# Value slabs ahead of query and key slabs, rotary halves from a raw copy on SyncE's queue, and values centered by token

## The chip, the cores and the metric

The kernel runs on one NeuronCore of a Trainium2 chip. The metric is the time of one execution in microseconds (us); the median of three runs before the change is 1317.97 us (1314.72 to 1320.16).

## The reference, cut to what matters

Two transformer-like layers follow each other on a sequence of 512 tokens and 1024 channels. The change touches the start of the first one, its retention mixer: eight heads of 64 channels, with rotary positions, a decayed causal mask and a normalization over each head's 64 channels.

```
h = rmsnorm(x, norm_mix)                       # x * rsqrt(mean(x^2) + eps) * gain
p = h @ w_in
q, k, v, g = split(p[..., :2048], 4)           # 512 channels each
q = rope(q); k = rope(k) * 64 ** -0.5
y[i] = sum_{j <= i} (q[i] . k[j]) * decay[i - j] * v[j]
mu = mean(y, head); var = mean((y - mu)^2, head)
y_ret = silu(g) * ((y - mu) * rsqrt(var + eps) * w + b)

rope(x1, x2) = (x1 * cos - x2 * sin, x2 * cos + x1 * sin)   # halves of 32 channels of a head
```

The rest of the first layer (an RWKV mixer whose projections share the input h, a cross-attention, an MLP) and the whole second layer are left as they are.

## The kernel before, in words

All work is float32. The weights come as 189 slabs of 128 x 1024 values (512 KB). A slab is loaded on SyncE's DMA queue into one of four buffers `w_raw`. ScalarE rounds it to `w_hi` (`split_hi`), GpSimd writes what is left to `w_lo` (`w_raw - w_hi`), and TensorE multiplies in three terms: high by high, low by high, high by low. So each slab is 24 matmuls with 512 columns. Each engine has its own program, written out by hand; semaphores such as `slab_done`, `w_hi_ready`, `w_lo_ready` and `tile_taken` order them. SyncE loads slab s once slab s-4 is done. ScalarE rounds slab s+2 once slab s is done.

An ordinary slab holds 128 output channels and all eight blocks of 128 input channels; its result is one PSUM bank [128 channels, 512 tokens], bank 0 or 1 in turn, and VectorE has to take it (`tile_taken`) before the slab after the next starts (`begin`). A wide slab (`wide`) holds 512 output channels and two of the eight input blocks, and four of them add up in four PSUM banks, with tokens on the partitions. The values of the retention are such: slabs 8 to 11.

The order of slabs before: 0 to 3 queries, 4 to 7 keys, 8 to 11 values, 12 to 14 the RWKV low-rank inputs, 15 to 30 the rest of the first mixer. `S_RET` is 12: the scores of head h stand behind slab 12+h, and the product with the values (`ret_out`) behind every second one. `S_PREP` (19) sets the place of the preparation steps behind it.

Start (lines 313 to 331 and 431 to 441): the input x comes in four transfers right behind slab 0. ScalarE rounds each of the eight blocks of x times the gain to `a_hi`; VectorE writes the remainder `a_lo`. The squares of x are made on GpSimd for three blocks and on ScalarE for five, and summed on both GpSimd and VectorE; two matmuls behind slab 0 with a matrix of ones finish the sum over channels, and from it come `rstd` and, with it, every scaled tile. Slab 0 uses all eight blocks of x, so it follows `a_lo` block by block.

Query and key tiles (s = 0 to 7): VectorE takes the bank times `rstd` into `qk`. ScalarE issues four DMAs that write the tile with its halves swapped to `rot` (`swap_halves`, line 458). VectorE computes `rot * sin`, `qk * cos` and their sum (`rope`), one tile later. ScalarE rounds two half tiles (`ret_hi`), VectorE writes their remainders (`ret_lo`), and ScalarE issues two DMAs that stack high and low parts for the scores (`ret_stack`, line 477). All score matmuls wait until all eight tiles are stacked.

Values: VectorE scales the four banks by the token's `rstd` (`r_tok`) into `v_ret`. The decay matrices (2 MB) are loaded at slab 8 on ScalarE's queue.

The retention's output is centered over the head's channels by four matmuls with the matrix `center` (line 1528), behind slab 22 (`S_PREP + 3`); ScalarE then copies and squares the result, and the variances are summed behind slab 24.

Of the kernel before, what the change touches and what calls it, by code (L numbers as in the profile page):

```python
# [12 lines left out]
P = 128  # L13
# [14 lines left out]
N_POOL_SQ = 3  # L28
# [4 lines left out]
S_RQ, S_RK, S_RV = 0, 4, 8  # L33
S_WA, S_G0, S_G1 = 12, 13, 14
S_K, S_R, S_V, S_RG = 15, 19, 23, 27
S_RET = S_RV + 4
# [33 lines left out]
def hybrid_blocks(nc, ins, out):  # L70
# [7 lines left out]
    with ctx:  # L78
# [70 lines left out]
        rot = at("rot", 52, [P, 2, T])  # L149
# [111 lines left out]
        inv2 = small[:, 148:150]  # L261
        out_sd = small[:, 152:156]
# [4 lines left out]
        y_lo = at("y_lo", 78, [P, KC, T], F32R)  # L267

# [41 lines left out]
        def _(sp):  # L310
# [6 lines left out]
            for s in range(4):  # L317
                sp.dma_start(w_raw[:, s, :], W[s]).then_inc(S(f"w_loaded{s}"), 16)
                if s == 0:
                    for i in range(4):  # L320
                        load_x(i)
# [6 lines left out]
            with sp.Fori(1, NSLAB // 4) as r:  # L328
# [13 lines left out]
        def _(pool):  # L342
# [3 lines left out]
            def x_squares(kc):  # L346
                pool.wait_ge(S(f"x_loaded{kc // 2}"), 16)
                mul(sq_in[:, kc, :], x_in[:, kc, :], x_in[:, kc, :], "x_sq_pool")

            for s in range(NSLAB + 2):  # L350
# [4 lines left out]
                if s == 0:  # L355

                    for kc in range(N_POOL_SQ):
                        x_squares(kc)
                        if kc > 0:
                            pool.wait_ge(S("x_sq_pool"), 2 * kc)  # L360
                            mul(sq_in[:, 0, :], sq_in[:, 0, :], sq_in[:, kc, :], "x_sq_pool", ALU.add)

# [30 lines left out]
        def _(act):  # L393
# [43 lines left out]
            split_hi(1)  # L437
            for kc in range(N_POOL_SQ, KC):
                x_squares(kc)
            act.wait_ge(S("ssq_done"), 1)  # L440
            actv(rstd[:], psum[7][:], sqrt, bias=C("eps6"), scale=1.0 / DM).then_inc(A("rms_ready"), 1)
# [9 lines left out]
            def swap_halves(j):  # L451

                act.wait_ge(S("tile_taken"), j + 1)
                if j >= 2:
                    act.wait_ge(S("rope_done"), j - 1)
                for r in range(0, P, HD // 2):
                    o = r ^ (HD // 2)
                    act.dma_start(rot[o:o + HD // 2, j % 2, :], qk[r:r + HD // 2, j, :]).then_inc(S(f"rot_loaded{j % 2}"), 16)
# [5 lines left out]
            def ret_hi(j):  # L464
                act.wait_ge(S("rope_done"), j + 1)
# [4 lines left out]
            def ret_stack(j):  # L470

                act.wait_ge(S("q_lo_ready"), 2 * j + 2)
                act.wait_ge(S("q_hi_ready"), 2 * j + 2)
                for k in range(2):
                    r, other = slice(HD * k, HD * k + HD), slice(HD - HD * k, P - HD * k)
                    src = ret_part(j, k)[r] if j < NF else qk_lo[r, j, :]
                    act.dma_start(ret_part(j, k)[other].bitcast(F32), src.bitcast(F32)).then_inc(S("q_stacked"), 16)
# [6 lines left out]
            for s in range(S_MK):  # L484
                split_hi(s + 2)
                if s == 1:
                    swap_halves(0)

# [3 lines left out]
                if s == S_RV:  # L492
                    act.dma_start(w0[:], ins["w0"]).then_inc(S("decay_loaded"), 16)
                    act.dma_start(decay[:], ins["decay"]).then_inc(S("decay_loaded"), 16)
                if 1 <= s < S_RV:
                    swap_halves(s)
                if 3 <= s < 11:
                    ret_hi(s - 3)
                if 4 <= s < 12:
                    ret_stack(s - 4)  # L500
                if s > S_RG:
                    silu(s - S_RG - 1)
                if s in (S_RET + 2, S_RET + 4, S_RET + 6, S_RET + 8):
# [24 lines left out]
                if s == S_PREP + 3:  # L528
                    for f in range(NF):
                        act.wait_ge(S("gn_cent_done"), f + 1)  # L530
                        actv(qk[:, 4 + f, :], psum[2 + f][:], copy).then_inc(A("act_step"), 1)
                        actv(qk[:, f, :], psum[2 + f][:], square).then_inc(A("gn_sq"), 1)
# [288 lines left out]
        def _(dve):  # L821
# [47 lines left out]
            def x_square_sum(kc):  # L869
                dve.wait_ge(S("xn_sq"), kc - N_POOL_SQ + 1)  # L870
                total = sq_in[:, N_POOL_SQ, :]
# [12 lines left out]
            for kc in range(N_POOL_SQ + 1, KC):  # L884
# [9 lines left out]
            step(ts(trig[:, 3, :], trig[:, 2, :], -magic, None, ALU.add))  # L894
            dve.wait_ge(S("rms_ready"), 1)
            recip(rstd[:], rstd[:]).then_inc(D("rstd_ready"), 1)

            def rope(j):

                dve.wait_ge(S(f"rot_loaded{j % 2}"), 16 * 4 * (j // 2 + 1))  # L900
                step(tt(tmp[:, 0, :], rot[:, j % 2, :], sin_r[:], ALU.mult))
                step(tt(qk[:, j, :], qk[:, j, :], cos_r[:], ALU.mult))
                tt(qk[:, j, :], qk[:, j, :], tmp[:, 0, :], ALU.add).then_inc(D("rope_done"), 1)

            def ret_lo(j):

                for k in range(2):
                    r = slice(HD * k, HD * k + HD)
                    dve.wait_ge(S("q_hi_ready"), 2 * j + k + 1)
# [48 lines left out]
            for s in range(S_MK):  # L958
                if S_RV <= s < S_WA - 1:
                    if s == S_RV:  # L960
                        rope(7)
                    if s < S_RV + 3:
# [1208 lines left out]
```

## Time and profile before

| | before |
|---|---|
| median of three runs | 1317.97 us |
| the profiled execution | 1315.84 us |
| its span | 1314.0 us |
| TensorE matmul busy | 1261.0 us, 96% |
| weight loads | 1003.8 us, 76% |
| VectorE busy | 703.7 us, 54% |
| ScalarE busy | 543.0 us, 41% |
| GpSimd busy | 532.2 us, 41% |
| chain that ended last | TensorE 78%, VectorE 14%, ScalarE 4% |

The profiled execution lies 2.13 us below the median of the runs. In the page, PE is TensorE, PEld its weight loads, DVE VectorE, ACT ScalarE, POOL GpSimd and SP SyncE; a "q" behind a name is that engine's DMA queue. A row of the timeline gives the start of an instruction, how long it was busy, its engine, its line, its operation, what it writes and reads, and how many like it were merged. Ends of matmuls are modelled, since they are pipelined: the distance between starts is the better measure. VectorE's and ScalarE's instructions go through two or three helpers, so their line is that of a helper (840, 844, 848 and 407) and they are told apart by their tiles.

### The profile page before, as it was taken

The page shows a single profiled execution, that of the slowest core. Times are in us where ns is not written, and L with a number is a line of the kernel's source. Part 1 is how long each engine was busy: PE and PEld are TensorE (multiplying, and loading weights), DVE is VectorE, ACT ScalarE, POOL GpSimd, SP SyncE. Part 2 cuts the span into 40 slices and gives each one's busy share as a digit, 9 for nine tenths or more (in the row PEclk, how much of TensorE's full clock was granted, in tenths as well). Part 3 has the DMA queues.
Part 4 walks back from the last instruction along what each step waited for, and adds up shares of the span by engine and source line. Part 5 has one row for each costly group of instructions (what it writes and reads, how often), then busy time and mean ns, then how long its engine had stood idle before and what let it go on. Part 6 is the DMA issues. An engine that isn't in the chain of part 4 may idle for free.

```text
span 1314.0 us, 20798 instructions
## 1 busy us (share of the span) xinstructions
PE 1261.0 (96%) x8336; PEld 1003.8 (76%) x8336; DVE 703.7 (54%) x828; ACT 543.0 (41%) x731; POOL 532.2 (41%) x244
## 2 busy tenths in 40 slices
PE   5999999888899999999999999999999999999997
PEld 3777766677787877788888888888776777777876
DVE  7888756757659532336225133154467855443742
ACT  5333263344353433543223122135343458886242
POOL 4443322720157732264444444445534332223444
PEclk9999999999999999999999999999999999999999
DMA  6571111110054221122222222222422321112322
GB/s 223 159 230 65 65 49 48 65 35 4 5 176 160 96 81 49 49 96 96 97 96 96 97 97 96 98 97 98 150 90 85 99 88 49 65 65 71 98 91 79
DMA packets 35098, 119.91 MB, mean 91 GB/s; under 512 B 4544, under 2 KB 4672, under 8 KB 34624
## 3 DMA queue, kind: packets, MB, share of 16 engines
q1 hardware_dynamic: 29232, 104.73, 23.9%
q10 hardware_dynamic: 5776, 13.90, 3.4%
q8 instruction: 66, 1.08, 0.3%
q14 instruction: 24, 0.20, 0.1%
HBM read 111.01 MB, written 2.10 MB: 86 GB/s over the span
## 4 chain that ended last, share of the span: by engine, by line
PE 78%; DVE 14%; ACT 4%; issue 2%; ACTq 1%; DMA 1%; POOL 0%; DVEq 0%; SPq 0%
PE banks L1393 20%; PE banks L1394 20%; PE banks L1395 20%; DVE y_mid L840 2%; DVE tmp L840 1%; PE banks L1856 1%; PE banks L1414 1%; PE banks L1872 1%; PE banks L1416 1%; PE banks L1415 1%; PE banks L1961 1%; DVE qk L840 1%; PE banks L1946 1%; DVE a_lo L848 1%; DVE yk L840 1%
## 5 line engine op out<-in xcount | busy, mean ns | idle before, releaser
L344 POOL TENSOR_TENSOR w_lo<-w_raw,w_hi 128x1024 fp32r<-128x1024 f32 x145 | 354.0, 2442 | 536.4 <-ACT w_hi L407 536.2
L407 ACT ACTIVATE w_hi<-w_raw 128x1024 fp32r<-128x1024 f32 x145 | 153.8, 1061 | 333.4 <-PE banks L1395 213.3
L1393 PE MATMUL banks<-a_hi,w_hi 128*128 128x512 f32 x584 | 235.3, 403 | 15.3 <-DVE a_lo L848 13.3
L1395 PE MATMUL banks<-a_hi,w_lo 128*128 128x512 f32 x616 | 241.1, 391 | 0.0
L1394 PE MATMUL banks<-a_lo,w_hi 128*128 128x512 f32 x584 | 228.6, 391 | 0.0
L1395 PE MATMUL banks<-b_hi,w_lo 128*128 128x512 f32 x384 | 149.5, 389 | 0.0
L1393 PEld LDWEIGHTS banks<-a_hi,w_hi 128*128 128x128 f32 x584 | 110.2, 189 | 49.6 <-issue 17.1
L840 DVE TENSOR_TENSOR x_res<-banks,x_res 128x512 f32<-128x512 f32 x62 | 42.9, 692 | 180.5 <-PE banks L1395 178.5
L1395 PEld LDWEIGHTS banks<-a_hi,w_lo 128*128 128x128 f32 x616 | 116.2, 189 | 24.9
L344 POOL TENSOR_TENSOR w_lo<-w_raw,w_hi_mlp 128x1024 fp32r<-128x1024 f32 x36 | 87.3, 2426 | 106.4 <-ACT w_hi_mlp L407 106.4
L1394 PEld LDWEIGHTS banks<-a_lo,w_hi 128*128 128x128 f32 x584 | 110.5, 189 | 21.7 <-issue 0.7
L1393 PE MATMUL banks<-b_hi,w_hi 128*128 128x512 f32 x256 | 101.5, 396 | 0.0
L1394 PE MATMUL banks<-b_lo,w_hi 128*128 128x512 f32 x256 | 99.6, 389 | 0.0
L1395 PE MATMUL banks<-m_hi,w_lo 128*128 128x512 f32 x256 | 99.6, 389 | 0.0
L1395 PEld LDWEIGHTS banks<-b_hi,w_lo 128*128 128x128 f32 x384 | 72.1, 188 | 15.0
L407 ACT ACTIVATE w_hi_mlp<-w_raw 128x1024 fp32r<-128x1024 f32 x36 | 38.2, 1061 | 65.8 <-DMA w_raw<-in_weights 65.4
L407 ACT ACT_TABLE_LOAD x48 | 61.6, 1283 | 8.8 <-DVE qk L840 1.6
L407 ACT ACTIVATE m_hi<-m_mid 128x512 fp32r<-128x512 f32 x32 | 20.2, 632 | 98.5 <-DVE m_mid L848 98.5
L840 DVE TENSOR_TENSOR m_mid<-banks,rstd 128x512 f32<-128x512 f32 x32 | 22.1, 692 | 65.9 <-PE banks L1395 65.7
L1393 PEld LDWEIGHTS banks<-b_hi,w_hi 128*128 128x128 f32 x256 | 48.1, 188 | 10.9 <-issue 1.0
L1394 PEld LDWEIGHTS banks<-b_lo,w_hi 128*128 128x128 f32 x256 | 48.1, 188 | 10.8 <-issue 1.0
L1395 PEld LDWEIGHTS banks<-m_hi,w_lo 128*128 128x128 f32 x256 | 48.0, 188 | 10.0
(376 smaller groups left out, 2366.7 us busy)
## 6 DMA issues: line engine op xcount, KB each, us to landing
w_raw<-in_weights SPq DMA_DIRECT2D x189, 512.0 KB, 3.2
x_in<-in_x SPq DMA_DIRECT2D x4, 512.0 KB, 7.0
rot<-qk ACTq DMA_DIRECT2D x32, 64.0 KB, 2.1
decay<-in_decay ACTq DMA_DIRECT2D x1, 2048.0 KB, 8.8
x_res<-in_x ACTq DMA_DIRECT2D x4, 512.0 KB, 5.6
consts<-in_consts SPq DMA_DIRECT2D x1, 1209.0 KB, 12.1
q_twice<-q_twice ACTq DMA_DIRECT2D x8, 128.0 KB, 3.5
k_stack<-qk_lo ACTq DMA_DIRECT2D x8, 128.0 KB, 3.9
```

The source lines that it names most:

```text
L344: nc.gpsimd.tensor_tensor(o, a, b, op).then_inc(S(name), 1)
L407: return nc.scalar.activation(o, a, f, **kw)
L840: return nc.vector.tensor_tensor(o, a, b, op)
L848: return nc.vector.scalar_tensor_tensor(out=o, in0=a, scalar=s1, in1=b, op0=op0, op1=op1)
L1393: mm(o, high[:, w], hi[:, kc, :], start=kc == first, stop=False)
L1394: mm(o, high[:, w], lo[:, kc, :], start=False, stop=False)
L1395: done = mm(o, w_lo[:, s % 4, w], hi[:, kc, :], start=False, stop=kc == last)
L1414: mm(o, hi[:, kc, c], high[:, w], start=kc == 0, stop=False)
L1415: mm(o, lo[:, kc, c], high[:, w], start=False, stop=False)
L1416: last = mm(o, hi[:, kc, c], w_lo[:, s % 4, w], start=False, stop=kc == KC - 1)
L1856: last = mm(o, xq[:, 2 * h + d, t * P:(t + 1) * P], mem_k[:, 2 * h + d, :], start=d == 0, stop=d == 1)
L1872: last = mm(psum[6 + d][:], mem_v[:, m, h * MEM + d * P:h * MEM + (d + 1) * P], prob_t[:, h % 2, m, :], start=m == 0, stop=m == 1)
```

## The change

- The four value slabs come first (`S_RV = 0`), then query and key slabs in pairs (`S_QK = 4`): the query tile and the key tile of the same two heads behind each other (`head_tile`). A value slab needs two blocks of x, so it waits for these alone; the values add up in banks 2 to 5.
- Loads: x's first two transfers come behind slab 0, the other two behind slab 1. The squares of x are all on ScalarE (eight), the sums on VectorE (seven), one matmul (instead of two) behind slab 2. The decay matrices are issued behind this matmul.
- A query or key tile: ScalarE copies the raw bank to `raw` (`raw_tile`); VectorE takes the bank times `cos_r`, which now holds cos times rstd; SyncE issues the four half-swapping DMAs from `raw` (between its weight loads); `rope` is then two operations instead of three.
- The tile of slab 5 (i = 1) is followed on VectorE by the values: four reductions over 64 channels each (`v_mean`), one small scaling, and four operations that scale and subtract the mean, so that the retention's output has mean zero. The four `center` matmuls fall away; ScalarE copies and squares each pair of heads' output directly.
- `S_RET` is 10: scores of head 0 stand behind slab 10, those of head 1 behind slab 11, and so on; each pair of heads waits only for its own two tiles (`q_stacked0` to `q_stacked3`). `S_PREP` moves from 19 to 17. `rope(7)` and the last two `ret_lo` run behind slabs 12 and 13.

```diff
-S_RQ, S_RK, S_RV = 0, 4, 8
+S_RV, S_QK = 0, 4
-S_RET = S_RV + 4
+S_RET = S_QK + 6
+        def qk_taken(i):
+            return i + 1 if i < 2 else S_QK + i + 1
+        def head_tile(i):
+            return i // 2 + NF * (i % 2)
...
+            for s in range(4, 16):
+                sp.wait_ge(S("slab_done"), s - 3)
+                sp.dma_start(w_raw[:, s % 4, :], W[s]).then_inc(S(f"w_loaded{s % 4}"), 16)
+                i = s - 4 - S_QK
+                if 0 <= i < 8:
+                    sp.wait_ge(S("raw_ready"), i + 1)
+                    if i >= 2:
+                        sp.wait_ge(S("rope_done"), i - 1)
+                    for r in range(0, P, HD // 2):
+                        o = r ^ (HD // 2)
+                        sp.dma_start(rot[o:o + HD // 2, i % 2, :], raw[r:r + HD // 2, i % 2, :]).then_inc(S(f"rot_loaded{i % 2}"), 16)
...
+            def raw_tile(i):
+                act.wait_ge(S("slab_done"), S_QK + i + 1)
+                if i >= 2:
+                    act.wait_ge(S(f"rot_loaded{i % 2}"), 16 * 4 * (i // 2))
+                actv(raw[:, i % 2, :], psum[(S_QK + i) % 2][:], copy).then_inc(A("raw_ready"), 1)
...
             for s in range(S_MK):
-                split_hi(s + 2)
+                i = s - S_QK
+                if 0 <= i < 8:
+                    raw_tile(i)
+                if s > 0:
+                    split_hi(s + 2)
+                if 2 <= i < 10:
+                    ret_hi(i - 2)
+                if 3 <= i < 11:
+                    ret_stack(i - 3)
...
-                tt(qk[:, s, :], bank[:], rstd[:], ALU.mult).then_inc(D("tile_taken"), 1)
+                if i < 8:
+                    dve.wait_ge(S("raw_ready"), i + 1)
+                    tt(qk[:, head_tile(i), :], bank[:], cos_r[:], ALU.mult).then_inc(D("tile_taken"), 1)
+                    if i >= 1:
+                        rope(i - 1)
+                    if i >= 2:
+                        ret_lo(i - 2)
+                    if i == 1:
+                        dve.wait_ge(S("column_done"), 1)
+                        cp(r_tok[:], psum[6][:, 0:8]).then_inc(D("column_ready"), 1)
+                        for t in range(TT):
+                            hold()
+                            step(nc.vector.tensor_reduce(v_mean[:, t, :], heads(psum[2 + t][:]), axis=AX.X, op=ALU.add))
+                        step(stt(v_mean, v_mean, 1.0 / HD, scale, ALU.mult, ALU.mult))
+                        for t in range(TT):
+                            stt(heads(v_ret[:, t, :]), heads(psum[2 + t][:]), r_tok[:, 2 * t:2 * t + 1], mean, ALU.mult, ALU.subtract).then_inc(D("tile_taken"), 1)
...
                 if S_RET <= s < S_RET + RH:
                     h = s - S_RET
+                    if h % 2 == 0:
+                        pe.wait_ge(S("q_lo_ready"), 2 * h + 4)
+                        pe.wait_ge(S(f"q_stacked{h // 2}"), 4 * 16)
                     if h == 0:
-                        pe.wait_ge(S("q_lo_ready"), 16)
-                        pe.wait_ge(S("q_stacked"), 16 * 16)
                         pe.wait_ge(S("tile_taken"), S_RET)
+                        pe.wait_ge(S("column_ready"), 1)
...
-                    for f in range(NF):
-                        mm(psum[2 + f][:], C("center"), qk[:, f, :], start=True, stop=True).then_inc(S("gn_cent_done"), 1)
```

## Rows read from the trace of the kernel before

**Rows 1.** Waits of TensorE, 0 to 110 us: who waited for whom, us, times, longest.
```profile
PE banks L1393 <- DVE a_lo L848: 13.3, 5, 9.8
PE banks L1414 <- POOL w_lo L344: 1.4, 1, 1.4
```

**Rows 2.** Busy time by stretch: length, busy us of each engine, PEclk, DMA share, GB/s.
```profile
10.00:25.00 15.00, 11.44 (x29) 6.56 (x29) 13.82 (x13) 9.46 (x13) 9.49 (x6) 0.89 0.71 284
190.00:210.00 20.00, 20.00 (x67) 10.83 (x68) 10.72 (x8) 6.84 (x9) 4.18 (x2) 1.00 0.13 45
```

**Rows 3.** Timeline of TensorE: start us, busy us, instruction, count.
```profile
9.84 0.77 PE L1393 MATMUL banks<-a_hi,w_hi 128*128 128x512 f32 x1 [9.84 <-DVE a_lo L848]
10.40 0.63 PE L1394 MATMUL banks<-a_lo,w_hi 128*128 128x512 f32 x1
10.83 0.63 PE L1395 MATMUL banks<-a_hi,w_lo 128*128 128x512 f32 x1
...
13.22 0.39 PE L1394 MATMUL banks<-a_lo,w_hi 128*128 128x512 f32 x1
...
24.29 1.12 PE L1494 MATMUL banks<-sq_in,consts 128*128 128x512 f32 x2
...
42.33 0.50 PE L1393 MATMUL banks<-a_hi,w_hi 128*128 128x512 f32 x1 [0.49 <-POOL w_lo L344]
...
95.08 0.44 PE L1427 MATMUL banks<-q_twice,k_stack 128*128 128x512 f32 x1
...
103.89 0.45 PE L1393 MATMUL banks<-a_hi,w_hi 128*128 128x512 f32 x1
...
109.51 0.65 PE L1441 MATMUL banks<-s_ret,v_ret 128*64 128x512 f32 x2
```

**Rows 4.** Timeline of ScalarE, VectorE and GpSimd at the start.
```profile
8.01 6.42 ACT L407 ACTIVATE a_hi<-x_in,params 128x512 fp32r<-128x512 f32 x8 [1.28 <-DMA x_in<-in_x]
15.61 3.28 ACT L407 ACTIVATE sq_in<-x_in 128x512 f32<-128x512 f32 x5
...
8.76 12.29 DVE L848 SCALAR_TENSOR_TENSOR a_lo<-x_in,params,a_hi 128x512 fp32r<-128x512 f32 x8 [3.08 <-ACT a_hi L407]
26.31 3.35 DVE L856 RECIPROCAL rstd<-rstd 128x512 f32<-128x512 f32 x1
...
9.10 2.94 POOL L344 TENSOR_TENSOR sq_in<-x_in 128x512 f32<-128x512 f32 x2
```

**Rows 5.** Timeline of one query tile: VectorE, then GpSimd and ScalarE's queue.
```profile
50.32 0.69 DVE L840 TENSOR_TENSOR qk<-banks,rstd 128x512 f32<-128x512 f32 x1
51.12 2.44 DVE L840 TENSOR_TENSOR tmp<-rot,sin_r 128x512 f32<-128x512 f32 x1
...
54.32 0.69 DVE L840 TENSOR_TENSOR qk<-qk,tmp 128x512 f32<-128x512 f32 x1
55.11 1.48 DVE L840 TENSOR_TENSOR q_low<-qk,q_twice 64x512 fp32r<-64x512 f32 x2
...
50.62 2.39 POOL L344 TENSOR_TENSOR w_lo<-w_raw,w_hi 128x1024 fp32r<-128x1024 f32 x1 [4.02 <-ACT w_hi L407]
...
51.05 2.44 ACTq L458 DMA_DIRECT2D rot<-qk  x4
```

**Rows 6.** Timeline of VectorE and ScalarE, 90 to 112 us.
```profile
90.58 3.11 DVE L844 TENSOR_SCALAR v_ret<-banks,small 128x512 f32<-128x512 f32 x4
100.43 2.06 DVE L840 TENSOR_TENSOR s_ret<-banks,decay 128x512 f32<-128x512 f32 x4
...
111.93 0.60 ACT L407 ACTIVATE qk<-banks 128x512 f32<-128x512 f32 x1 [1.21 <-PE banks L1441]
```

**Rows 7.** Groups by line, shapes kept apart: count, busy us, mean ns, idle before.
```profile
L1267 DVE TENSOR_REDUCE small<-banks 128x1 f32<-128x512 f32 x32 | 22.1, 692 | 6.6 <-PE banks L1938 3.8
```

**Rows 8.** DMA issues (the page's part 6): count, KB each, us to landing.
```profile
rot<-qk ACTq DMA_DIRECT2D x32, 64.0 KB, 2.1
```

**Rows 9.** The chain that ended last, in order of time: start us, us, what.
```profile
179.00 3.63 PE banks L1528 x8
```

More of the change, by code:

```diff
@@ L148, in hybrid_blocks @@
         tmp = at("tmp", 148, [P, 1, T])
-        rot = at("rot", 52, [P, 2, T])
+        rot = at("rot", 152, [P, 2, T])
+        raw = at("raw", 156, [P, 2, T])
         q_twice = [at("q_twice0", 134, [P, NF, T], F32R), at("q_twice1", 192, [P, NF, T], F32R)]
@@ L261, in hybrid_blocks @@
         inv2 = small[:, 148:150]
+        v_mean = small[:, 160:192].rearrange("p (t h) -> p t h", t=TT)
         out_sd = small[:, 152:156]
@@ L318, in _ @@
                 sp.dma_start(w_raw[:, s, :], W[s]).then_inc(S(f"w_loaded{s}"), 16)
-                if s == 0:
-                    for i in range(4):
-                        load_x(i)
+                if s < 2:
+                    load_x(2 * s)
+                    load_x(2 * s + 1)
                 if s == 1:
@@ L436, in _ @@
                 x_hi(kc)
-            split_hi(1)
-            for kc in range(N_POOL_SQ, KC):
+                if kc == 3:
+                    split_hi(1)
+            split_hi(2)
+            for kc in range(KC):
                 x_squares(kc)
-            act.wait_ge(S("ssq_done"), 1)
-            actv(rstd[:], psum[7][:], sqrt, bias=C("eps6"), scale=1.0 / DM).then_inc(A("rms_ready"), 1)
             def exps(f):
@@ L883, in _ @@
                 x_lo(kc)
-            for kc in range(N_POOL_SQ + 1, KC):
+            for kc in range(1, KC):
                 x_square_sum(kc)
@@ L894, in _, with rope, ret_lo @@
             step(ts(trig[:, 3, :], trig[:, 2, :], -magic, None, ALU.add))
+            step(stt(trig[:, 1, :], trig[:, 3, :], -c1, trig[:, 1, :], ALU.mult, ALU.add))
+            step(stt(trig[:, 1, :], trig[:, 3, :], c1 - two_pi, trig[:, 1, :], ALU.mult, ALU.add))
+            ts(trig[:, 0, :], trig[:, 1, :], -3.1415925, 3.1415925, ALU.max, ALU.min).then_inc(D("angle_ready"), 1)
             dve.wait_ge(S("rms_ready"), 1)
             recip(rstd[:], rstd[:]).then_inc(D("rstd_ready"), 1)
[L898 to L902, printed above, removed]
+            dve.wait_ge(S("sines_ready"), 1)
+            step(tt(trig[:, 2, :], trig[:, 1, :], trig[:, 1, :], ALU.mult))
+            step(ts(cos_r[:], trig[:, 2, :], -2.0, 1.0, ALU.mult, ALU.add))
+            step(tt(cos_r[:], cos_r[:], rstd[:], ALU.mult))
+            step(tt(sin_r[:], sin_r[:], rstd[:], ALU.mult))
+            def rope(i):
+                j = head_tile(i)
+                dve.wait_ge(S(f"rot_loaded{i % 2}"), 16 * 4 * (i // 2 + 1))
+                step(tt(tmp[:, 0, :], rot[:, i % 2, :], sin_r[:], ALU.mult))
                 tt(qk[:, j, :], qk[:, j, :], tmp[:, 0, :], ALU.add).then_inc(D("rope_done"), 1)
-            def ret_lo(j):
+            def ret_lo(i):
+                j = head_tile(i)
                 for k in range(2):
                     r = slice(HD * k, HD * k + HD)
-                    dve.wait_ge(S("q_hi_ready"), 2 * j + k + 1)
+                    dve.wait_ge(S("q_hi_ready"), 2 * i + k + 1)
                     high = q_twice[k][r, j, :] if j < NF else k_stack[k][r, j - NF, :]
@@ L999, in _ @@
                 if s == S_RET:
-                    dve.wait_ge(S("masks_loaded"), 48)
-                    step(cp(spread_r[:], C("spread")))
                     dve.wait_ge(S("decay_loaded"), 32)
@@ L1004, in _ @@
                     masked_scores(s - S_RET)
+                if s == S_WA:
+                    rope(7)
+                if S_WA <= s < S_WA + 2:
+                    ret_lo(s - S_WA + 6)
                 for i in ((0, 1) if s == S_PREP + 1 else (2, 3) if s == S_PREP + 2 else ()):
@@ L1408, in wide @@
                 for i, kc in enumerate(kcs):
+                    if ready:
+                        pe.wait_ge(S(ready), kc + 1)
                     for t in range(hi.shape[2] // P):
@@ L2008, in _ @@
                         pe.wait_ge(S("q_lo_ready"), 16 + 10)
[L2009 removed]
+                        pe.wait_ge(S("q_stacked"), 10 * 16)
                     scores2(i)
```

129 lines of the change are left out of this document (41 added, 88 removed).

## The prediction

> **What bounds the kernel now.** I read the page's busy shares first (TensorE 96%), then TensorE's waits: in the first 110 us it waits 13.3 us for `a_lo` and only 1.4 us for `w_lo` besides [rows 1]. Then the busy time by stretch: from 10 to 25 us TensorE is busy 11.44 us of 15 at a granted clock of 0.89, while VectorE is busy 13.82 us; from 190 to 210 us it is never idle [rows 2]. So time can be won at the start, or by removing matmuls behind it. Last I read the timelines of the other engines for who is late next.
>
> **The start.** Before, slab 0 needs all eight `a_lo`, which take VectorE 12.29 us, 1.5 us each, while GpSimd squares beside it [rows 4]; the next slabs stand behind the sum of squares at 24.29 us, and slab 4 begins at 42.33 us after a wait of 0.49 [rows 3], so four slabs are done at 41.8. After, a value slab needs two blocks. The first matmul stays at 9.84 (slab 0's weights and the first `a_lo` are not earlier). Matmuls start 0.43 apart (10.40, 10.83), at half clock, until about 13.2, then 0.23 apart [rows 3]: 8 at 0.43 and 16 at 0.23 end slab 0 at 16.9. A slab in the full flow is 109.51 - 103.89 = 5.6 us [rows 3]. `a_hi` comes every 0.8 us [rows 4], the `a_lo` 0.8 us each without GpSimd's squares, so blocks 2 and 3 are ready near 12 us and all eight near 18, ahead of slabs 1 to 3. Slab 1 ends at 22.5, slab 2 at 28.1. ScalarE's eight squares (0.66 each, 15.61 to 18.9 for five [rows 4]) start behind `w_hi` of slab 2 at 18.1 and end at 23.4; VectorE's seven sums follow them, so the one remaining pair of passes (1.1 us, the row at 24.29 [rows 3]) runs at once: 29.2. Slab 3 ends at 34.8. Start: 41.8 - 34.8 = **7.0 won**.
>
> Hidden beside slab 3: two DMA issues, the root and the 3.35 us reciprocal [rows 4], the sines, and four operations for `cos_r` and `sin_r` at 0.7 end near 40.3; the raw copy of slab 4 is there at 41.0. The cover is 0.7 us; beyond it, each microsecond delays every tile.
>
> **The tiles.** Before, VectorE spends 50.32 to 56.6 on a tile. The product with `sin_r` takes 2.44 instead of 0.69 because GpSimd's `w_lo` runs from 50.62 to 53.01 [rows 5]: it ends 0.55 behind it. The take from PSUM (0.69) under the same `w_lo` is not held up. I price every VectorE operation so: with both inputs in SBUF it waits for a running `w_lo` (2.4 us a slab); with a PSUM input it doesn't. After, a tile is take 0.8, sine product 0.7, sum 0.8, `ret_lo` 1.6 = 3.9, plus up to 2.4 for the `w_lo`. One product (0.73) is gone. The values cost VectorE 0.2 + 4 x 0.78 (a 512-column reduction from PSUM: 692 ns, plus 0.09 for its semaphore [rows 7]) + 0.2 + 4 x 0.8 (nearest: `v_ret` 3.11 for four [rows 6]) = 6.7, against 3.1 before. A broadcast operand or a 64-channel reduction could cost between the plain 0.69 and twice it; I take the plain one, and the upper end adds 5.
>
> I follow the engines from the end of slab 4 at 40.4. The token column takes 1.0, slab 5 (i = 1) ends at 47.0. Its tile is taken 47.8 to 48.5, `rope(0)` is held by `w_lo` until 51.9, the values run to 58.6, tile 2 is taken by 59.3. Slab 8 needs that bank and could begin at 58.2: **1.1 lost**. `rope(1)` (held to 63.2), `ret_lo(0)`, the spread cast 0.7: tile 3 taken at 66.3, slab 9 could begin at 65.0: **1.3**. Tile 4 is taken at 72.6 against 72.0: **0.7**. Tile 5 at 79.0 against the end of slab 10 at 78.3, for which the scores of head 0 wait: **0.7**. These scores take 1.2, slab 11 ends at 85.8. VectorE meanwhile: `rope(4)`, `ret_lo(3)`, take 6, `rope(5)` (held to 85.9), `ret_lo(4)`, and the masking of head 0, four operations 2.06 us [rows 6], ends at 89.7; the scores of head 1 wait for it: **3.9**. Slab 12 ends at 96.5. In these tiles `w_lo` holds VectorE 11 us in all. Behind slab 12 VectorE is late with the masking of head 2 and 3 and catches up at slab 15 without another stall above 0.6.
>
> Before, slab 12 ends at 95.1 [rows 3], with no scores done; after, at 96.5 with two heads' scores (2.4) done, and the old 0.5 us wait in front of head 1 is gone: net gain there 1.5 to 2, I take 1.8. So of 7.0 won, and about 2.5 of small waits of the old order [rows 1, 3] that also go, 7.7 are given back.
>
> **ScalarE and SyncE.** ScalarE gains a raw copy, 0.6 each (the row at 111.93 [rows 6]), in front of `split_hi`, so `w_lo` is ready 0.65 + 1.06 + 2.4 + 0.2 = 4.3 us behind the slab before: 1.3 before it is needed. ScalarE loses four DMA issues, 2.44 us a tile [rows 5]. They go to SyncE behind a weight load's issue; SyncE then waits for the raw copy and for `rope` of two tiles before, and behind it stands only the weight load of a slab not needed for two slabs. The halves land at 0.65 + 2.5 + 2.1 [rows 8] = 5.3 after the slab, and VectorE wants them 0.8 behind the next take, 7.0 after: cover 1.7. The decay load moves to about 30 us, where weight loads have two slabs of cover. All nothing.
>
> The same step weighed with the Trainium skill, page "DMA: Bandwidth & Descriptors", section "Issuing engines are not separate DMA queues": transfers from any engine run on the same 16 DMA engines, and another issuer saves only issue time. By it the halves wait for the weight slab whether SyncE or ScalarE issues them; the sum stays, and no run before shows them on SyncE's queue.
>
> **The centering.** The four `center` matmuls stand on the path for 3.63 us [rows 9], in a stretch where TensorE is never idle [rows 2], with VectorE half idle: **3.6 won**. Four squares on ScalarE move to the scores' stretch, where it idles. `S_PREP` two slabs earlier moves work of the same amount under slabs that TensorE fills anyway: nothing.
>
> **Sum.** 1.8 + 3.6 = 5.4. Against the profiled execution: 1315.84 - 5.4 = 1310.4. That execution lies 2.1 below the median of the runs, which I forecast: 1317.97 - 5.4 = 1312.6.
>
> **Rivals.**
> - *VectorE keeps up.* If `w_lo` falls on operations from PSUM, or TensorE's lead of a slab swallows the lateness, the five stalls (7.7) vanish: 5.4 + 7.7 = 13.1, time 1304.9. For it: the long values block and the maskings read PSUM only, and before VectorE was as late without stalling TensorE. Against: 37 us of operations alone stand between take 1 and the second masking, and TensorE needs 41.4 for its part, so only 4 us of holding are free.
> - *`w_lo` holds fully.* Seven `w_lo` at 2.4 are 16.8 instead of 11: 5.8 more, gain -0.4, time 1318.4. The Trainium skill says, page "SBUF — State Buffer", section "Who interferes with whom", that an instruction of VectorE with two SBUF inputs and a GpSimd one that reads SBUF shut each other out for the whole instruction. By it 2.4 a slab is the most it costs; the row at 51.12 agrees.
> - *The start is not won.* If the second slab's weights, or the clock, are late, everything moves: with half of the 7.0 gone, gain 1.9, time 1316.1.
> - *Slower: a ring of two engines.* VectorE's take waits for the raw copy, ScalarE's raw copy stands behind `ret_stack`, that waits for `ret_lo`, which stands behind VectorE's take and `rope`. If these run one behind the other, a tile costs 0.65 + 0.8 + 1.5 + 2.4 + 1.6 + 1.2 = 8.2 against 5.6: 7 x 2.6 = 18 lost instead of 7.7, time 1312.6 + 10.5 = 1323.1, slower. It decides once VectorE is a whole tile behind. Against: `ret_stack` serves a tile three back and needs what VectorE ended one tile before.
> - *It doesn't do what it says:* scores two slabs earlier remove nothing from TensorE; if they only bring the 3.9 us stall forward, they are part of the loss in the forecast. Time as forecast.
>
> **Numbers.** Forecast (gain 2.5 to 8): 0.42. VectorE keeps up, wholly or mostly: 0.28. Holds fully: 0.11. Start not won: 0.07. Ring: 0.12. 0.5% is 6.6 us, about what a measurement can tell here: faster than 1311.4 are the second case and a third of the first, 0.28 + 0.14 = 0.42; slower than 1324.6 two thirds of the ring (its dearer tiles, and spread), 0.08; the same, 0.50. The range runs from the rival that keeps up, 1304.5, to the one that holds fully with a microsecond of spread, 1319.5; the spread of the runs before (1314.7 to 1320.2) is covered by it.
>
> **What would show it.** The first slab ends near 17 and slab 4 begins near 35. VectorE without idle time from about 48 to 96, the stall in front of head 1's scores the longest. No row of line 1528. Two operations of `rope` per tile, one of them near 2.4. Wrong would be: TensorE waiting for `raw`, `rot` or `w_lo`; the reductions above 1 us; no wait at all at slabs 8 to 11.

## The result, and the profile after

| | before | after |
|---|---|---|
| median | 1319.01 us (20 runs, 1314.72 to 1321.09) | 1316.57 us (20 runs, 1312.25 to 1319.01) |
| the profiled execution, its span | 1315.84, 1314.0 | 1313.46, 1311.7 |
| TensorE / VectorE / ScalarE / GpSimd busy, us | 1261.0 / 703.7 / 543.0 / 532.2 | 1259.1 / 706.1 / 547.1 / 524.4 |

The medians lie 2.4 us apart. The ratio of after to before is 0.9976 (95% interval 0.9967 to 0.9985): 3.2 us faster, between 2.0 and 4.3. A second group of runs gave 0.997 (0.9954 to 0.9986). The forecast was 5.4. The twenty runs of before also put it at 1319.01, where the forecast stood on three runs and 1317.97.

Waits of TensorE in the kernel after, 0 to 130 us (who waited for whom: us, times, longest); they answer to [rows 1]:

```profile
PE banks L1431 <- DVE a_lo L857: 9.8, 1, 9.8
PE banks L1408 <- DVE qk L849: 3.0, 1, 3.0
PE banks L1444 <- DVE s_ret L849: 2.7, 1, 2.7
```

The wait for `a_lo` is now only the wait for the first block: the 3.5 us inside slab 0 are gone, and so are the waits for `w_lo`. Two new ones stand there instead. L1408 is the first matmul of an ordinary slab, waiting for the take of a tile; L1444 is the first score matmul of head 1, waiting for the masking of head 0.

The start, ScalarE and VectorE of the kernel after (timeline: start, us, instruction, count), against [rows 4]:

```profile
7.79 3.17 ACT L419 ACTIVATE a_hi<-x_in,params 128x512 fp32r<-128x512 f32 x4 [1.13 <-DMA x_in<-in_x]
8.55 3.66 DVE L857 SCALAR_TENSOR_TENSOR a_lo<-x_in,params,a_hi 128x512 fp32r<-128x512 f32 x4 [2.86 <-ACT a_hi L419]
12.96 4.74 DVE L857 SCALAR_TENSOR_TENSOR a_lo<-x_in,params,a_hi 128x512 fp32r<-128x512 f32 x4 [0.75 <-ACT a_hi L419]
18.35 5.28 ACT L419 ACTIVATE sq_in<-x_in 128x512 f32<-128x512 f32 x8
19.68 8.45 DVE L849 TENSOR_TENSOR sq_in<-sq_in 128x512 f32<-128x512 f32 x7 [1.99 <-ACT sq_in L419]
```

The eight `a_lo` take 8.4 us of work instead of 12.3, in two groups, and slabs 0 to 3 run without a wait.

### The profile page after: what moved, and what is told of

Same layout as the page of the kernel before. It is cut to its first block, busy times and chain, and to the rows that moved or that the text cites. A ratio compares the mean times of both kernels' runs of the same rounds, so it can differ in the third digit from the quotient of the medians.

```text
span 1311.7 us, 20753 instructions
## 1 busy us (share of the span) xinstructions
PE 1259.1 (96%) x8326; PEld 1007.0 (77%) x8326; DVE 706.1 (54%) x830; ACT 547.1 (42%) x738; POOL 524.4 (40%) x239
## 4 chain that ended last, share of the span: by engine, by line
PE 78%; DVE 15%; ACT 3%; issue 3%; DMA 0%; POOL 0%; DVEq 0%; POOLq 0%; SPq 0%; ACTq 0%
PE banks L1408 20%; PE banks L1409 19%; PE banks L1410 19%; DVE y_mid L849 2%; DVE tmp L849 1%; PE banks L1431 1%; PE banks L1868 1%; PE banks L1432 1%; PE banks L1433 1%; PE banks L1884 1%; DVE qk L849 1%; PE banks L1973 1%; PE banks L1958 1%; PE banks L1636 1%; DVE yk L849 1%
## 5 line engine op out<-in xcount | busy, mean ns | idle before, releaser
L1408 PE MATMUL banks<-a_hi,w_hi 128*128 128x512 f32 x584 | 233.4, 400 | 4.5 <-DVE qk L849 3.8
L1408 PEld LDWEIGHTS banks<-a_hi,w_hi 128*128 128x128 f32 x584 | 110.3, 189 | 36.6 <-issue 10.9
L1408 PE MATMUL banks<-b_hi,w_hi 128*128 128x512 f32 x256 | 101.5, 396 | 0.0
L1408 PEld LDWEIGHTS banks<-b_hi,w_hi 128*128 128x128 f32 x256 | 48.1, 188 | 10.9 <-issue 1.0
L1409 PEld LDWEIGHTS banks<-b_lo,w_hi 128*128 128x128 f32 x256 | 48.1, 188 | 10.8 <-issue 1.0
## 6 DMA issues: line engine op xcount, KB each, us to landing
consts<-in_consts SPq DMA_DIRECT2D x1, 1209.0 KB, 12.3
```

The source lines that it names most:

```text
L1408: mm(o, high[:, w], hi[:, kc, :], start=kc == first, stop=False)
L1409: mm(o, high[:, w], lo[:, kc, :], start=False, stop=False)
```

## Where the forecast and the trace part

The first matmul behind slab 30 is the same piece of work in every version (line 1574 before, 1586 after); its start marks the end of all that the change touches. Timeline of TensorE, before and then after:

```profile
253.29 0.94 PE L1574 MATMUL banks<-consts,vx 128*128 128x128 f32 x6
```
```profile
248.12 2.05 PE L1586 MATMUL banks<-consts,vx 128*128 128x128 f32 x16
```

So 5.2 us are won there, against the 5.4 forecast for the whole kernel. The spans differ by only 2.3.

Part of these 5.2 us is luck. Slabs 0 to 3 are the same work in the kernel after and in every variant of it below, yet slab 4 starts between 34.46 and 36.18 us in their eleven traces, 35.2 on average. The two rows are the start of slab 4 in the kernel after and in the variant `both`:

```profile
34.64 0.39 PE L1408 MATMUL banks<-a_hi,w_hi 128*128 128x512 f32 x1
```
```profile
36.18 0.39 PE L1410 MATMUL banks<-a_hi,w_hi 128*128 128x512 f32 x1
```

The two differ in slab 0: its matmuls start 0.43 us apart until 13.3 us in the first and until 16.3 us in the second. The trace of after is one of the early ones. The stretch from the start of slab 4 to the marker behind slab 30 does not have this scatter: 213.4 or 213.5 us in all three traces with this order of work (after, `a0_after`, `rot_act`), against 211.0 and 210.3 in the two traces of before. With the average start the change wins 42.4 (the mean of 42.33 and 42.48) - 35.2 = 7.2 us up to slab 4 and loses 2.8 from there to slab 30: 4.4.

Inside these 248 us the parts came out differently from the forecast. Timeline of VectorE in the kernel after, around the values:

```profile
47.61 0.69 DVE L849 TENSOR_TENSOR qk<-banks,cos_r 128x512 f32<-128x512 f32 x1 [5.24 <-ACT raw L419]
48.40 0.69 DVE L849 TENSOR_TENSOR tmp<-rot,sin_r 128x512 f32<-128x512 f32 x1
49.13 2.77 DVE L849 TENSOR_TENSOR qk<-qk,tmp 128x512 f32<-128x512 f32 x1
52.00 0.17 DVE L861 COPY small<-banks 128x8 f32<-128x8 f32 x1
52.20 2.87 DVE L995 TENSOR_REDUCE small<-banks 128x8 f32<-128x512 f32 x4
55.10 1.55 DVE L857 SCALAR_TENSOR_TENSOR small<-small 128x32 f32<-128x32 f32 x1
56.69 3.11 DVE L857 SCALAR_TENSOR_TENSOR v_ret<-banks,small 128x512 f32<-128x512 f32 x4
59.93 0.69 DVE L849 TENSOR_TENSOR qk<-banks,cos_r 128x512 f32<-128x512 f32 x1
```

The reader sees three things. The first row has 5.24 us of idle time in front of it. The reductions and the centering cost what plain operations cost (2.87 and 3.11 us for four each). And the scaling of 32 columns takes 1.55 us: both its inputs are in SBUF, and GpSimd's `w_lo` runs beside it, from 54.21 to 56.60. The forecast gave it 0.2. So tile 2 is taken at 60.6, not 59.3.

```profile
54.21 2.39 POOL L368 TENSOR_TENSOR w_lo<-w_raw,w_hi 128x1024 fp32r<-128x1024 f32 x1 [2.86 <-ACT w_hi L419]
```

TensorE's slab 8, in the kernel after (timeline):

```profile
57.38 0.39 PE L1410 MATMUL banks<-a_hi,w_lo 128*128 128x512 f32 x1
60.77 0.48 PE L1408 MATMUL banks<-a_hi,w_hi 128*128 128x512 f32 x1 [3.00 <-DVE qk L849]
61.07 0.60 PE L1409 MATMUL banks<-a_lo,w_hi 128*128 128x512 f32 x1
61.48 0.63 PE L1410 MATMUL banks<-a_hi,w_lo 128*128 128x512 f32 x1
...
64.46 0.41 PE L1408 MATMUL banks<-a_hi,w_hi 128*128 128x512 f32 x1
64.72 0.39 PE L1409 MATMUL banks<-a_lo,w_hi 128*128 128x512 f32 x1
```

Behind the wait of 3.00 us the matmuls start about 0.42 apart, half clock, until 64.46: nine in 3.69 us instead of 2.05, so 1.6 us more. By stretch (length, busy time of the engines, granted clock, DMA share, GB/s), kernel after:

```profile
60.00:65.00 5.00, 4.23 (x12) 3.37 (x13) 4.55 (x6) 1.26 (x2) 2.01 (x1) 0.66 0.18 60
65.00:86.00 21.00, 20.70 (x94) 16.90 (x92) 19.08 (x21) 9.02 (x13) 7.19 (x3) 1.00 0.59 172
86.00:92.00 6.00, 3.64 (x11) 3.21 (x12) 5.39 (x9) 2.65 (x4) 2.37 (x1) 0.72 0.58 175
```

The second new wait ends at 88.36, behind the masking of head 0 (VectorE, then TensorE):

```profile
86.24 2.06 DVE L849 TENSOR_TENSOR s_ret<-banks,decay 128x512 f32<-128x512 f32 x4
```
```profile
88.36 0.80 PE L1444 MATMUL banks<-q_twice,k_stack 128*128 128x512 f32 x1 [2.66 <-DVE s_ret L849]
```

It is followed by the same slow pace: from the first score to the fourth matmul of the next slab it takes 3.64 us (88.36 to 92.00), where head 0 took 1.95 (78.81 to 80.76), so 1.7 us more (the expectations below reckon with 1.9). The Trainium skill, page "TensorE: Matmul & The Clock Gate", section "HAM oscillation — how this bites in real kernels", tells of a kernel whose TensorE is throttled again by its wait between two groups of matmuls and begins the next group slow. The trace agrees for these two waits (granted clock 0.66 from 60 to 65 us, 0.72 from 86 to 92); the last section has a wait of the same length where it does not. Two waits and their half clock are 5.7 + 3.3 = 9.0 us; the forecast had five waits with 7.7 and no clock in the sum.

## The experiments

All on one chip per group, five rounds, beside the kernel before. "At slab 30" is the start of that first matmul behind slab 30 in the trace; "from slab 4" is the same counted from the start of slab 4, so without the scatter of slab 0. The last column is the median less the start at slab 30; it sets a median of many executions against one trace.

| version | median, us | ratio to before (95%) | at slab 30 | from slab 4 | rest |
|---|---|---|---|---|---|
| before, first group | 1319.01 | | 253.29 | 211.0 | 1065.7 |
| after, first group | 1316.57 | 0.9976 (0.9967 to 0.9985) | 248.12 | 213.5 | 1068.5 |
| before, second group | 1321.24 | | | | 1068.2 |
| a0_after | 1317.82 | 0.997 (0.9954 to 0.9986) | 247.85 | 213.4 | 1070.0 |
| v_at0 | 1310.53 | 0.9907 (0.9892 to 0.9921) | 242.73 | 207.1 | 1067.8 |
| mask_first | 1313.87 | 0.9933 (0.9918 to 0.9948) | 244.45 | 209.0 | 1069.4 |
| both | 1308.56 | 0.9898 (0.9883 to 0.9913) | 240.29 | 204.1 | 1068.3 |
| before, third group | 1320.59 | | | | 1067.5 |
| late_scores | 1313.37 | 0.9956 (0.9942 to 0.997) | 246.30 | 211.5 | 1067.1 |
| small_wlo | 1307.95 | 0.9911 (0.9895 to 0.9928) | 240.31 | 204.6 | 1067.6 |
| rot_act | 1315.48 | 0.9961 (0.9946 to 0.9976) | 248.01 | 213.4 | 1067.5 |
| before, fourth group | 1319.52 | | | | 1066.5 |
| b_before | 1319.41 | 0.9995 (0.998 to 1.001) | 252.80 | 210.3 | 1066.6 |
| both2 | 1306.98 | 0.9896 (0.9876 to 0.9916) | 239.45 | 204.1 | 1067.5 |
| center_mm2 | 1313.48 | 0.9945 (0.9926 to 0.9963) | 245.64 | 210.5 | 1067.8 |
| both_center_mm2 | 1309.83 | 0.9923 (0.9903 to 0.9942) | 242.22 | 207.5 | 1067.6 |

(For before in the groups without a trace of its own the rest is reckoned with 253.05, the mean of its two traces. Its stretch from slab 4 is 210.6 on average.)

**The changed kernel again.** 

> The changed kernel again, as the reference of this group. Its trace showed TensorE waiting 3.0 us in front of slab 8 (for the take of tile 2) and 2.7 us in front of the scores of head 1 (for the masking of head 0), each followed by 8 to 12 matmuls 0.43 us apart instead of 0.23. Theory A (the same two waits are built into VectorE's order): both stand in this execution too, within 0.2 us, and the tail of half clock at the very end (16 small matmuls in 3.8 us) need not. Theory B (chance): the waits move or shrink by over 1 us. Time: 0.2 to 0.4% below before by either.

Both waits stand, 3.0 and 2.7 us, and the start behind slab 30 is the same within 0.3 us. Theory A holds. In the tail this execution ran faster than the first: its span is 1310.2, with the granted clock from 1290 us to the end at 0.91 against 0.77.

**The values block one tile earlier.**

```diff
-            return i + 1 if i < 2 else S_QK + i + 1
+            return i + 1 if i < 1 else S_QK + i + 1
-                    if i == 1:
+                    if i == 0:
                         dve.wait_ge(S("column_done"), 1)
```

> The values block (reductions, scaling, centering of the values) stands behind tile 0 instead of tile 1, where VectorE was idle for 5.24 us (42.4 to 47.6). Theory A (the stall at slab 8 is VectorE being late by this block, and the half clock behind it is a consequence of the stall): the 3.0 us wait and the 1.8 us of half-speed matmuls (9 matmuls, 0.2 us each too long) both go: 4 to 5 us faster than the changed kernel, the wait in front of head 1's scores stays near 2.5 us. Theory B (VectorE is late by its whole load, the stall only moves): TensorE's waits between 40 and 100 us add up to the same 5.7 us, under 1 us gained.

It is 7.3 us faster than a0_after by the medians, 5.1 at slab 30 and 6.3 counted from slab 4. The wait at slab 8 is gone, the other stands at 2.7. Its half clock is gone too, which neither theory had: 3.0 + 1.6 + 1.7 = 6.3. VectorE's timeline shows why the block costs nothing there:

```profile
42.72 0.69 DVE L849 TENSOR_TENSOR qk<-banks,cos_r 128x512 f32<-128x512 f32 x1
43.51 0.17 DVE L861 COPY small<-banks 128x8 f32<-128x8 f32 x1
43.71 2.87 DVE L995 TENSOR_REDUCE small<-banks 128x8 f32<-128x512 f32 x4
46.61 0.19 DVE L857 SCALAR_TENSOR_TENSOR small<-small 128x32 f32<-128x32 f32 x1
46.84 3.11 DVE L857 SCALAR_TENSOR_TENSOR v_ret<-banks,small 128x512 f32<-128x512 f32 x4
50.09 0.69 DVE L849 TENSOR_TENSOR qk<-banks,cos_r 128x512 f32<-128x512 f32 x1
```

The block fills the idle time, and the small scaling takes 0.19 instead of 1.55, since no `w_lo` runs beside it. Theory A holds for the stall; theory B, that it only moves, falls.

**Masking first.**

```diff
                     tt(qk[:, head_tile(i), :], bank[:], cos_r[:], ALU.mult).then_inc(D("tile_taken"), 1)
+                    if s >= S_RET:
+                        if s == S_RET:
+                            dve.wait_ge(S("decay_loaded"), 32)
+                        masked_scores(s - S_RET)
...
-                if S_RET <= s < S_RET + RH:
+                if S_WA <= s < S_RET + RH:
                     masked_scores(s - S_RET)
```

> At slabs 10 and 11 VectorE masks the scores directly behind the take of the tile, ahead of rope and ret_lo (instead of behind them). Nothing else changes, no work is added or removed. Theory A (the wait of 2.7 us in front of head 1's scores is the order on VectorE): masking of head 0 ends near 83.7 instead of 88.3, before slab 11 ends at 85.5, the wait and the 1.9 us of half clock behind it go: 4 to 5 us faster than the changed kernel. Theory B (VectorE is overbooked, so what is masked early is missing later): the stall comes back in front of slab 12 or 13 or of head 2's scores with 2 us or more, and the gain is under 1 us.

3.9 us faster than a0_after by the medians, 3.4 at slab 30, 4.4 from slab 4 (2.7 + 1.7). The wait in front of head 1's scores is gone, none comes back behind it, and only the 3.0 at slab 8 is left. The masking of head 0 ends before slab 11 does (timeline of VectorE):

```profile
81.62 0.69 DVE L849 TENSOR_TENSOR qk<-banks,cos_r 128x512 f32<-128x512 f32 x1
82.44 2.07 DVE L849 TENSOR_TENSOR s_ret<-banks,decay 128x512 f32<-128x512 f32 x4
84.62 0.69 DVE L849 TENSOR_TENSOR tmp<-rot,sin_r 128x512 f32<-128x512 f32 x1
```

So a change of order on VectorE, with the same work, is enough to remove this stall.

**Both edits.** 

> Both edits: values block behind tile 0, masking first at slabs 10 and 11. Theory A (two separate stalls, both a matter of order): 8 to 10 us faster than the changed kernel, 0.8 to 0.95% below before, no wait of TensorE over 1 us between 12 and 110 us, granted clock 1.00 from 60 to 110 us. Theory B (one shortage of VectorE): the gains don't add, 5 us or less together.

9.3 us faster than a0_after by the medians and from slab 4, and 1.0% faster than before. The two stalls add up (5.7 + 3.3 = 9.0). The single gains, 6.3 and 4.4, add to more, because v_at0 alone had already lost the second half clock of 1.7. From 60 to 110 us TensorE is never idle, at full clock:

```profile
60.00:110.00 50.00, 50.00 (x243) 39.78 (x243) 45.58 (x56) 20.90 (x28) 19.17 (x8) 1.00 0.50 147
```

**Late scores.**

```diff
-S_RET = S_QK + 6
+S_RET = S_QK + 8
```

> The changed kernel with the scores behind slabs 12 to 19 again (S_RET = S_QK + 8, so the preparation steps behind slab 19), all else as changed. Theory A (early scores put two maskings, 4.1 us, on VectorE where it is the bound, and save TensorE nothing): the 2.7 us wait and its 1.9 us of half clock go, 3 to 5 us faster than the changed kernel. Theory B (they use time in which VectorE would be idle, so it is late later without them): same time within 1 us, or slower, with waits of TensorE behind slabs 12 to 15.

1.5 us less at slab 30 than a0_after, 1.9 from slab 4, by the ratios 1.8 (their intervals overlap). TensorE's waits are 3.0, 1.4 and 0.8: the stall of 2.7 is replaced by two of 2.2 together, without the half clock that followed it. Neither theory holds as written: without the early scores 4.4 us of stall and half clock go, and 2.2 us of waits come back elsewhere.

**A short `w_lo`** for slabs 7 to 13 (the rest of the low terms of the weights is left out; TensorE reads these 128 columns for all eight blocks, in a line not shown, so its work is the same in number and shape).

```diff
-                    mul(w_lo[:, s % 4, :], w_raw[:, s % 4, :], hi_slot(s)[0].bitcast(F32), "w_lo_ready", ALU.subtract)
+                    n = 128 if 7 <= s <= 13 else 1024
+                    mul(w_lo[:, s % 4, 0:n], w_raw[:, s % 4, 0:n], hi_slot(s)[0][:, 0:n].bitcast(F32), "w_lo_ready", ALU.subtract)
```

> The changed kernel, but for slabs 7 to 13 GpSimd computes only the first 128 of 1024 columns of w_lo (TensorE uses these columns for all eight blocks, same number and shape of matmuls): that part of the computation is left out, to take GpSimd's 2.4 us per slab off. Theory A (VectorE's operations with two SBUF inputs are held for the whole of GpSimd's w_lo): no such operation between 55 and 96 us is over 0.8 us except where w_lo is still full, TensorE's waits go down from 5.7 to under 1.5 us, 6 to 9 us faster than the changed kernel. Theory B (these operations are slow for another reason, their DMA-written input or the semaphores): they stay near 2.2 us and the time stays.

By the ratios 7.8 us faster than a0_after, 7.5 at slab 30, 8.8 from slab 4; between 12 and 130 us TensorE waits 0.2 us in all. VectorE, same tiles:

```profile
50.18 0.83 DVE L850 TENSOR_TENSOR qk<-qk,tmp 128x512 f32<-128x512 f32 x1
54.22 0.19 DVE L858 SCALAR_TENSOR_TENSOR small<-small 128x32 f32<-128x32 f32 x1
71.31 0.69 DVE L850 TENSOR_TENSOR tmp<-rot,sin_r 128x512 f32<-128x512 f32 x1
```

The operations that took 2.77, 1.55 and 2.20 to 2.41 us take 0.83, 0.19 and 0.69. So it is GpSimd's `w_lo` that holds VectorE, and taking this away is enough to remove both stalls. In the kernel after the holding adds up to 9.9 us between 48 and 91 us (the excess over 0.69, and over 0.19 for the scaling), against 11 in the forecast.

**Rotary transfers on ScalarE's queue.** The lines below are added; the same four transfers are taken out of SyncE's program.

```diff
                 if s > 0:
                     split_hi(s + 2)
+                if 0 <= i < 8:
+                    act.wait_ge(S("raw_ready"), i + 1)
+                    if i >= 2:
+                        act.wait_ge(S("rope_done"), i - 1)
+                    for r in range(0, P, HD // 2):
+                        o = r ^ (HD // 2)
+                        act.dma_start(rot[o:o + HD // 2, i % 2, :], raw[r:r + HD // 2, i % 2, :]).then_inc(S(f"rot_loaded{i % 2}"), 16)
```

> The changed kernel with the four half-swapping DMAs of a tile issued on ScalarE's queue again, from the raw copy and behind split_hi. Theory A (ScalarE's issuing of 2.5 us a tile makes it the bound: 0.7 + 1.1 + 2.5 + 1.3 + 1.4 = 7.0 us a tile against 5.5 of TensorE): waits of TensorE for w_lo or raw at 6 to 8 tiles, 5 to 10 us slower than the changed kernel. Theory B (VectorE is the bound, the issuer doesn't matter): within 1 us of the changed kernel.

Theory A falls and theory B holds: the same two waits of 3.0 and 2.7 us, the marker behind slab 30 at 248.01 against 247.85, and 1.2 us faster by the ratios, well inside their intervals. My 7.0 us a tile for ScalarE counted wrongly: the issuing runs on its queue beside the rounding of the weights (row below), so only part of it adds. Timeline of ScalarE in this version:

```profile
68.12 0.60 ACT L411 ACTIVATE raw<-banks 128x512 f32<-128x512 f32 x1 [0.92 <-PE banks L1409]
68.83 1.06 ACT L411 ACTIVATE w_hi<-w_raw 128x1024 fp32r<-128x1024 f32 x1
68.91 2.64 ACTq L500 DMA_DIRECT2D rot<-raw  x4
71.65 1.29 ACT L411 ACTIVATE q_twice<-qk 64x512 fp32r<-64x512 f32 x2 [1.76 <-issue]
72.38 1.15 ACTq L481 DMA_DIRECT2D k_stack<-qk_lo  x2
73.65 0.60 ACT L411 ACTIVATE raw<-banks 128x512 f32<-128x512 f32 x1 [0.71 <-PE banks L1409]
```

The move to SyncE's queue, one of the change's named parts, brought nothing in this order of work. The halves land 2.4 us behind their issue from SyncE's queue and 2.3 from ScalarE's. The Trainium skill, page "DMA: Bandwidth & Descriptors", section "Issuing engines are not separate DMA queues", has it that the transfers run on the same 16 DMA engines whichever engine starts them; the trace agrees.

**Centering by matmul again**, in the changed kernel and in the version with both edits: four plain scalings of the values, and the four `center` matmuls behind slab 20. (The first run of this exchange, center_mm, gave no result; center_mm2 is the same with the matmuls on another semaphore.)

```diff
-                            stt(heads(v_ret[:, t, :]), heads(psum[2 + t][:]), r_tok[:, 2 * t:2 * t + 1], mean, ALU.mult, ALU.subtract).then_inc(D("tile_taken"), 1)
+                            ts(v_ret[:, t, :], psum[2 + t][:], r_tok[:, 2 * t:2 * t + 1], None, ALU.mult).then_inc(D("tile_taken"), 1)
...
+                    for f in range(NF):
+                        mm(psum[2 + f][:], C("center"), qk[:, f, :], start=True, stop=True).then_inc(S("y_ret_step"), 1)
```

> The changed kernel with the centering done again by four matmuls behind slab 20, and the values block back to four plain scalings behind tile 1 (3.1 us instead of 7.5 on VectorE). Theory A (centering by token wins 3.6 us on TensorE, but at this place its longer block on VectorE makes the 3.0 us stall at slab 8 and the half clock behind it): the wait at slab 8 is under 1 us, 3.6 us of matmuls come back, 0 to 3 us faster than the changed kernel (ratio 0.995 to 0.997). Theory B (matmuls removed are time won): 3.6 us slower than the changed kernel.

> The same exchange (centering by matmul, four plain scalings) in the version with the values block behind tile 0 and masking first. Theory A (with the block in time that VectorE has idle, the centering by token costs nothing and the four matmuls are its whole price): 3 to 4 us slower than both2. Theory B (the longer block still costs VectorE time that TensorE waits for): within 1.5 us of both2.

With the block behind tile 1, the matmuls are the better way: by the ratios 3.3 us faster than the changed kernel (0.9945 against 0.997; the intervals overlap), 2.9 from slab 4, and the wait at slab 8 is gone. The second wait is 2.7 us here too, without half clock behind it. With the block behind tile 0 the matmuls are the worse: 2.9 us slower than both2, 3.4 from slab 4. So centering by token is worth about 3 us, but only where VectorE has time for it; where the change put it, it cost more than it won.

**The kernel before, and both edits, a second time.** 

> The kernel before, once more, for a second trace of it. Its first trace came from one of its fastest executions (1315.84 us against a median of 1319.0). Theory A (that execution was lucky in the stretch of small matmuls behind the first mixer, where the clock falls in an irregular way; in the slabs nothing varies): up to the start of that stretch (253 us) this trace agrees with the first within 0.3 us, and it is later by 1 to 5 us behind it, at a lower granted clock there. Theory B (the kernel after loses something there by its own doing): this trace agrees with the first within 0.5 us at 370 us too.

> Values block behind tile 0 and masking first, once more, as the reference of this group. Theory A (chance in the stretch of small matmuls): the same as the first trace up to 240 us within 0.3 us; at 370 us it may differ by 1 to 5 us. Time: 0.8 to 1.1% below before.

Up to slab 30 the traces of before differ by 0.5 us, those of both edits by 0.8, a little over the 0.3 that was expected; from slab 4 those of both edits agree (204.1). The span of b_before is 1316.8 against 1314.0: 3.3 us more behind 253 us, for the same kernel, as theory A has it, 1.2 of it up to 425 us and most of the rest in the tail, where the granted clock from 1290 us to the end was 0.76 against 0.90 (before, then b_before).

```profile
1290.00:1320.00 30.00, 15.66 (x84) 13.27 (x83) 6.40 (x10) 5.99 (x9) 7.76 (x6) 0.90 0.18 70
```
```profile
1290.00:1320.00 30.00, 18.53 (x88) 15.92 (x86) 6.40 (x10) 5.99 (x9) 8.58 (x6) 0.76 0.18 70
```

**The stretch behind slab 30** runs from the marker to the first update of `x_res` on VectorE and is the same work in all versions. Its length, with the granted clock, in before, after and v_at0:

```profile
253.29:424.61 171.32, 147.64 (x3334) 128.78 (x3334) 118.36 (x154) 68.36 (x107) 60.41 (x30) 0.98 0.22 73
```
```profile
248.12:420.53 172.41, 148.73 (x3334) 129.76 (x3334) 118.45 (x154) 68.30 (x107) 61.29 (x31) 0.97 0.22 73
```
```profile
242.73:421.81 179.08, 153.85 (x3334) 134.16 (x3334) 118.83 (x154) 68.33 (x107) 61.33 (x31) 0.94 0.21 70
```

In these rows the same work takes longer where the granted clock was lower. The two traces of before give 171.3 and 172.5 us. The eleven of the changed versions give 172.4 to 179.1, and the three with the order of the kernel after differ among themselves by 3.9 (172.4, 173.0, 176.3). So one trace is no measure of this part. Whether the changed versions are slower here on average is open; v_at0's trace, with the longest stretch, is also the slowest of its six executions.

## Why the prediction was wrong, by its steps

- **The start:** 7.0 us forecast; slab 0 ends near 17.2 (16.9 forecast), the first matmul of slab 4 stands at 34.64 (34.8). The saving came out: 7.8 us in these traces, 7.2 with the average start. Its cover did not: `sin_r` is ready at 41.54, not 40.3, so the first tile is taken 0.8 us behind its raw copy. That each microsecond beyond the cover "delays every tile" was wrong, since VectorE then idles 5.24 us.
- **The tiles:** slab 12 ends at 96.9 (96.5 forecast). The total was right and its parts weren't. Five waits (1.1, 1.3, 0.7, 0.7, 3.9) were forecast, two came (3.0, 2.7). Missing were the half clock behind each (1.6 and 1.7 us, though the slow pace of the first matmuls stood in [rows 3]) and 1.4 us of holding of the small scaling, whose two SBUF inputs my own pricing rule covered. Slab 8 could also begin earlier, at 57.6 instead of 58.2: slabs in the flow are 5.44 us apart (46.72 to 52.16), and the 5.6 of the forecast was read from a slab that stands between scores and the product with the values. The three small waits did not come. The first stop, 3.0 and 1.6 us, is longer than the four forecast together (3.8), which would give VectorE the time to catch up; no run tests that by itself.
- **The cause of the stalls**, VectorE held by `w_lo` while it takes on the values and the maskings: right, small_wlo shows it. But I treated it as a shortage (37 us of operations and 11 of holding). v_at0 and mask_first show that order was enough: with no work removed, both stalls go.
- **The centering, "3.6 won":** right for TensorE (3.4 from slab 4 in both_center_mm2), mis-sized as a step of this change. I booked 3.6 on TensorE and 3.6 more on VectorE in separate parts and never set one against the other. At this place the matmuls are 3.3 us faster (center_mm2), at the other 2.9 slower (both_center_mm2).
- **ScalarE and SyncE:** nothing forecast, nothing found.
- **The sum, 5.4, and the step that failed:** counted from slab 4, the forecast lost 1.6 us (7.7 of stalls given back, 2.5 of old waits and 3.6 of centering won). The traces lose 2.8 (210.6 to 213.4). The failed step is the term for the stalls, 7.7 given back: they are two waits of 5.7 us and 3.3 us of half clock, 9.0 in all, and the clock had no place in the sum. With the average start that leaves 4.4 us at slab 30. The 5.2 of the first pair of traces looked right mostly because the start was early by half a microsecond in the trace of after, which is luck. The same reckoning (7.2 for the start, and the difference from slab 4) gives 8.9 for mask_first, 6.3 for late_scores, 7.4 for center_mm2, 10.3 for both_center_mm2 and 13.7 for both edits. The ratios give 8.8, 5.8, 7.3, 10.2, and 13.5 and 13.7. For v_at0 (10.8, by the ratio 12.3) and small_wlo (13.2 and 11.8) it is 1.5 off.
- **From slab 30 to the end:** the forecast took the gain at slab 30 as the gain at the end. The ratios give 3.2 (2.0 to 4.3) and 4.0 (1.8 to 6.1) for the kernel after, and 5.1 for rot_act, whose trace is the same up to slab 30, against 4.4. So 0.4 to 1.2 us are missing for the kernel after, 4.4 lying just outside the first interval, and none for rot_act. Whether this is the changed kernel's own or chance is open. The last column of the table says no more: 1067 to 1070 for all changed versions, 1065.7 to 1068.2 for before.
- **The rivals:** "VectorE keeps up" was not this kernel, but both edits behave as it says (13.1 us below before forecast, 13.5 and 13.7 found by the ratios). "Holds fully" (9.9 us of holding, not 16.8), "the start is not won" and the ring did not come. "It doesn't do what it says" was right of the early scores: late_scores is 1.9 us faster from slab 4.
- The forecast counted from the median of three runs; over twenty it lies 1.0 us higher.

## What to carry to other kernels

When work moves to the engine that is next in line, look in its timeline for idle time right beside the place, and put it there: the same values block cost TensorE a wait of 3.0 us behind tile 1 and none behind tile 0. On that engine, order what TensorE waits for first (the take, then the masking) and what only later slabs need behind it. A removal on one engine that is paid by an addition on another is one term of the sum, priced at its place, and a wait of TensorE of about 3 us is priced with the slow matmuls that may follow it.

## What the runs showed of the hardware

A wait of 2.7 us was not always followed by half clock. In the kernel after, a0_after and rot_act, where the wait of 3.0 us stands before it, the clock fell (0.72 from 86 to 92 us in the kernel after). In v_at0 and center_mm2, where that first wait is gone, the same wait of 2.67 us in front of the same scores left it at full speed (v_at0):

```profile
80.00:86.00 6.00, 3.33 (x18) 2.59 (x17) 5.32 (x9) 2.91 (x4) 2.27 (x1) 1.00 0.48 149
86.00:92.00 6.00, 6.00 (x29) 4.47 (x29) 5.12 (x9) 0.38 (x1) 0.11 (x1) 1.00 0.18 42
```

And an operation of VectorE on 32 columns can cost eight times its time (1.55 against 0.19 us) if a long GpSimd instruction runs beside it and both its inputs are in SBUF; its own size does not limit how long it is held.
